# Decode rows of q and k first, their prompt rows as three fp32r products, cached scores among them

**Profiler page.** How to read it: one execution, slowest core, us unless ns; L and a number is a source line. 1 busy time by engine, 2 the same in 40 slices (tenths; PEclk the granted TensorE clock), 3 DMA queues, 4 the chain that set the end, 5 groups by cost and what they waited for, 6 DMA issues and landing times.

```text
span 1764.0 us, 22681 instructions
## 1 busy us (share of the span) xinstructions
PE 1696.8 (96%) x8446; PEld 1319.4 (75%) x8446; DVE 1183.1 (67%) x1522; ACT 824.0 (47%) x853; POOL 142.8 (8%) x138
## 2 busy tenths in 40 slices
PE   7999999999999999999999999999999999999993
PEld 4645487689999664648767888888888888888883
DVE  2687535354543367663524798988888888888895
ACT  1122211144442212221112677777777778777772
POOL 0530000000000063000003200000000000000000
PEclk9999999999999999999998999999999999999997
DMA  9656553855534535655385689999999999999992
GB/s 319 199 204 215 214 197 109 294 186 175 179 132 144 181 122 204 217 218 191 139 302 182 213 301 366 394 361 390 364 388 375 376 378 376 387 373 382 373 397 64
DMA packets 220720, 466.71 MB, mean 265 GB/s; under 512 B 11150, under 2 KB 50248, under 8 KB 220630
## 3 DMA queue, kind: packets, MB, share of 16 engines
q1 hardware_dynamic: 213446, 444.76, 69.6%
q0 software_dynamic: 4896, 16.77, 3.4%
q10 hardware_dynamic: 2304, 4.20, 0.6%
HBM read 447.10 MB, written 18.74 MB: 264 GB/s over the span
## 4 chain that ended last, share of the span: by engine, by line
PE 85%; DVE 7%; ACT 3%; issue 2%; DMA 2%; SPq 1%; ACTq 0%; DVEq 0%; POOLq 0%
PE bank L1227 83%; PE bank L1231 3%; DVE arena L2674 1%; DVE ring_low L2154 1%; ACT high L1778 1%; DMA out<-mem_rows 1%; DVE R L2288 0%; DMA y_rows<-arena,slot_row 0%; ACT arena L1842 0%; DVE st L2646 0%; DVE st L2567 0%; ACT SQ L1863 0%; SPq L730 0%; SPq L736 0%; DVE pair_in L2307 0%
## 5 line engine op out<-in xcount | busy, mean ns | idle before, releaser
L2154 DVE TENSOR_TENSOR ring_low<-ring,high 128x2048 fp32r<-128x2048 f32 x264 | 600.7, 2291 | 88.6 <-ACT high L1778 87.6
L1778 ACT ACTIVATE high<-ring 128x2048 fp32r<-128x2048 f32 x264 | 505.5, 1919 | 136.6 <-PE bank L1227 127.6
L1227 PE MATMUL bank<-high,xg_high 128*128 128x512 f32 x704 | 278.9, 396 | 4.4 <-DVE ring_low L2154 4.4
L1227 PE MATMUL bank<-ring_low,xg_high 128*128 128x512 f32 x704 | 275.1, 391 | 0.0
L1227 PE MATMUL bank<-high,xg_low 128*128 128x512 f32 x704 | 275.0, 391 | 0.0
L1227 PEld LDWEIGHTS bank<-high,xg_high 128*128 128x128 f32 x704 | 132.6, 188 | 34.9 <-DVE ring_low L2154 8.5
L1227 PEld LDWEIGHTS bank<-ring_low,xg_high 128*128 128x128 f32 x704 | 132.6, 188 | 28.3
L1227 PEld LDWEIGHTS bank<-high,xg_low 128*128 128x128 f32 x704 | 132.7, 189 | 26.3
L1842 ACT ACTIVATE arena<-bank 128x512 f32<-128x512 f32 (+3 forms) x89 | 43.1, 521 | 210.9 <-PE bank L1227 141.4
L1227 PE MATMUL bank<-high,he_high 128*128 128x512 f32 x352 | 139.1, 395 | 0.0
L1227 PE MATMUL bank<-ring_low,he_high 128*128 128x512 f32 x352 | 137.2, 390 | 0.0
(11 more groups left out here) (321 smaller groups left out, 2424.3 us busy)
## 6 DMA issues: line engine op xcount, KB each, us to landing
ring<-in_w_exp_gu SPq DMA_DIRECT2D x176, 1024.0 KB, 13.8
ring<-in_w_exp_down SPq DMA_DIRECT2D x40, 2048.0 KB, 15.8
ring<-in_w_in SPq DMA_DIRECT2D x12, 2048.0 KB, 11.6
ring<-in_w_ffn_gu SPq DMA_DIRECT2D x22, 1024.0 KB, 8.6
ring<-in_w_ckv SPq DMA_DIRECT2D x8, 2048.0 KB, 8.2
ring<-in_cache_mem_k SPq DMA_DIRECT2D x16, 1024.0 KB, 8.2
ring<-in_cache_mem_v SPq DMA_DIRECT2D x16, 1024.0 KB, 6.8
ring<-in_cache_attn_k SPq DMA_DIRECT2D x32, 256.0 KB, 4.2
```

Of the source, the lines that this page charges most:

```text
L1227: return M.matmul(out, lhsT, rhs, start=start, stop=stop)
L1778: S.activation(high_bufs[h % HIGH_BUFS][:], ring[:, s, j * HALF:(j + 1) * HALF], ACT.Copy).then_inc(split_high, 1)
L2154: V.tensor_tensor(ring_low[:, s, part], ring[:, s, part], high_bufs[h % HIGH_BUFS][:], ALU.subtract).then_inc(split_low, 1)
```

**Old kernel.**

- time before, median of 3 runs: 1769.95 us (1766.35 to 1770.01)
- the profiled execution's own time: 1765.79 us
- its span: 1764.0 us
- TensorE busy: 1696.8 us (96%)
- VectorE busy: 1183.1 us (67%)
- ScalarE busy: 824.0 us (47%)
- share of the chain that ended last: PE 85%, DVE 7%, ACT 3%
- granted TensorE clock, 26.1 to 41.6 us, and 41.6 to 58.8 us: 0.90, 1.00
- high part of 128x2048 weights on ScalarE, mean: 1.92 us
- decode rows of q split for the broadcast, on VectorE (two instructions): 0.41 and 1.63 us

**Reference program.**

```python
def _mixer(x, pos, k_pos, past_k, past_v, conv_prev, h0, layer, w_in, conv_w, ...):
    q, k, v, z, xbc, dt = jnp.split(x @ w_in, IN_SPLITS, axis=-1)   # x: rows x 1024, q and k: 512 columns each
    q = _rope(q.reshape(b, L, 2 * ATT_HEADS, ATT_QK_DIM), pos)
    k = _rope(k.reshape(b, L, 2 * ATT_HEADS, ATT_QK_DIM), pos)
    k_all = k if past_k is None else jnp.concatenate([past_k.astype(k.dtype), k], axis=1)
    ...
    att = _diff_attention(q, k_all, v_all, pos, k_pos, lam)
    xbc_pad = jnp.concatenate([conv_prev.astype(xbc.dtype), xbc], axis=1)
    conv = jax.nn.silu(conv_b + sum(xbc_pad[:, i:i + L] * conv_w[i] for i in range(CONV_WIDTH)))
    dt = jax.nn.softplus(dt + dt_bias)
    y, h_last = _ssd(xh, dt, a_head, bmat, cmat, h0)
    ...
    out = jnp.concatenate([att, y], axis=-1) @ w_out
```

**Patch.** The decode rows of q and k come first, then dt. Then the prompt rows of q, both row tiles at once, as three fp32r products: ScalarE makes the high part of x (`xq_high`) and of the weights (`tok_high_bufs`, halves of 128x2048), VectorE the low parts (`xq_low`, `ring_low`). For layer 1, q's high parts are made at the start of layer 0's last norm. Two broadcasts of decode rows of q follow, then the prompt rows of k with four broadcasts among them, then two more. VectorE takes the eight cached scores before the decays and the convolution. The pair of the decode rows of q has a buffer of its own. The cached keys are loaded ahead of the convolution's weights, and the transposes of the convolution's state (`scT`) come behind its third block. A PSUM group may now be finished in another order than it was opened (`finish_order`); the waits go by the order in which groups are finished.

```diff
...
@@ -197,17 +198,24 @@
             g.append(((l,) + name, by))
 
         for c in ("q", "k"):
-            for t in DECODE_FIRST:
-                add("V" if t == 2 else "A", "tok", c, t)
-                if c == "q" and t == DECODE_FIRST[0]:
-                    add("V", "dt")
+            add("V", "tok", c, 2)
+        add("V", "dt")
+        for c in ("q", "k"):
+            for t in range(2):
+                add("A", "tok", c, t)
+            if c == "q":
+                for b in range(2):
+                    add("V", "qb", b)
+            else:
+                for b in range(2, 8):
+                    add("V", "qb", b)
         add("V", "acs")
-        add("V", "scT")
         for m in range(8):
             add("V", "xbc", m)
-            add("V", "qb", m)
             if m == 0:
                 add("V", "dtb")
+            if m == 2:
+                add("V", "scT")
         for t in range(3):
             add("V" if t == 2 else "A", "tok", "v", t)
             if t == 1:
@@ -306,14 +314,25 @@
     return g
 
 
+def finish_order(groups):
+
+    names = [g for g, _ in groups]
+    for l in range(L):
+        for t in range(2):
+            names.remove((l, "tok", "k", t))
+        at = names.index((l, "qb", 5)) + 1
+        names[at:at] = [(l, "tok", "k", t) for t in range(2)]
+    return names
+
+
 def ring_chunks():
 
 
     c = [(("x",), 2, "pe", ("xin", 4)), (("mem",), 1, "pe", ("mem", 3))]
     for l in range(L):
         c += [((l, n), 1, "pe", (l, "tok", n, DECODE_FIRST[-1])) for n in ("q", "k")]
+        c += [((l, "K", i), 8, "v", (l, "qb", 4 * i + 3)) for i in range(2)]
         c += [((l, "xbc0"), 1, "pe", (l, "xbc", 3)), ((l, "xbc1"), 1, "pe", (l, "xbc", 7))]
-        c += [((l, "K", i), 8, "v", (l, "qb", 4 * i + 3)) for i in range(2)]
         c += [((l, n), 1, "pe", (l, "tok", n, 2)) for n in ("v", "z")]
         c += [((l, "state"), 1, "st", l)]
         c += [((l, "ckv", i), 1, "pe", (l, "mkv", 2 * i + 1)) for i in range(3)]
@@ -493,6 +512,11 @@
         pSx = sqf[0:64, 1024:1281]
         sbt = sqf[0:64, 2048:2112]
         pair_in = parts_in("pair_in", "SQ", 1536, [512])
+        pair_q = parts_in("pair_q", "arena", share + 512, [512])
+        tok_high_bufs = [parts_in("tok_high0", "arena", 3 * 1024, [HALF]),
+                         parts_in("tok_high1", "arena", share + 1024, [HALF])]
+        xq_high = parts_in("xq_high", "SQ", 0, [KT, T])
+        xq_low = parts_in("xq_low", "R", 0, [KT, T])
 
         mkT = carve(8 * 256, 0).rearrange("p (m n) -> p m n", m=8)
         qcT = carve(8 * T).rearrange("p (m n) -> p m n", m=8)
...
@@ -736,13 +767,12 @@
                         sp.dma_start(wdt[:, n], a["w_in"][n, :, 3072:3080].rearrange("(k p) n -> p k n", p=P)
                                      ).then_inc(small_landed, 16)
                     sp.dma_start(wr[:], a["w_router"][0].rearrange("(k p) n -> p k n", p=P)).then_inc(small_landed, 16)
-                for key, c0 in (("k", 512), ("xbc0", 2048), ("xbc1", 2560)):
-                    columns((l, key), w_in, c0)
+                columns((l, "k"), w_in, 512)
                 if l == 0:
                     sp.wait_ge(ptab_landed, 16)
                 for i in range(2):
                     pages((l, "K", i), a["cache_attn_k"][l], 4 * i)
-                for key, c0 in (("v", 1024), ("z", 1536)):
+                for key, c0 in (("xbc0", 2048), ("xbc1", 2560), ("v", 1024), ("z", 1536)):
                     columns((l, key), w_in, c0)
                 s = rg.claim(sp, (l, "state"))
                 sp.dma_start(ring[:, s, :].rearrange("p (j n) -> p j n", j=32),
...
@@ -924,6 +950,11 @@
                     step.done(G.tensor_tensor(w, x[:, :, 0, :], sin, ALU.mult))
                     G.tensor_tensor(o[:, :, 1, :], o[:, :, 1, :], w, ALU.add).then_inc(rope_ready.sem, 1)
                     rope_ready.wait(pool, l, i)
+                    if i == 0:
+
+                        passed(pool, (l, "tok", "k", 1))
+                        pool.dma_start(sc_in, a["state_conv"][l].rearrange("b i n -> (b i) n")
+                                       ).then_inc(conv_state_landed, 16)
                 for t in range(2):
                     store(o_kp[l, 0, t * P:(t + 1) * P].rearrange("t h d -> t (h d)"), qkr[:, t, 512:1024])
                 store(o_ks[l, :, 0].rearrange("b h d -> b (h d)"), qkr[0:8, 2, 512:1024])
@@ -1375,19 +1406,59 @@
                         last = mm(bk[:], memT[:, k, t * P:(t + 1) * P], w[:, k, :], k == 0, k == KT - 1)
                     full(last)
 
+                def cached_row(b):
+
+                    bk = turns.open(pe, (l, "qb", b))
+                    if b == 0:
+                        pair_ready.wait(pe, l)
+                    full(on_all(bk, b, pair_q))
+
+                def prompt_rows(c, between):
+
+                    s = rg.arrived(pe, (l, c))
+                    low = ring_low[:, s, :].rearrange("p (k n) -> p k n", k=KT)
+                    bks = [turns.open(pe, (l, "tok", c, t)) for t in range(2)]
+                    for j in range(2):
+                        pe.wait_ge(tok_high, tok_half(l, c, j) + 1)
+                        high = tok_high_bufs[j].rearrange("p (k n) -> p k n", k=4)
+                        for t in range(2):
+                            for kk in range(4):
+                                k = 4 * j + kk
+                                if c == "q" and t == 0:
+                                    xq_high_ready.wait(pe, l, k)
+                                mm(bks[t][:], xq_high[:, k, t * P:(t + 1) * P], high[:, kk, :], k == 0, False)
+                            for kk in range(4):
+                                k = 4 * j + kk
+                                if c == "q" and t == 0:
+                                    xq_low_ready.wait(pe, l, k)
+                                last = mm(bks[t][:], xq_low[:, k, t * P:(t + 1) * P], high[:, kk, :], False, False)
+                            if t:
+                                last.then_inc(tok_high_used, 1)
+                            if between:
+                                cached_row(2 + 2 * j + t)
+                    for t in range(2):
+                        for k in range(KT):
+                            if t == 0 and k % 4 == 0:
+                                pe.wait_ge(tok_low, tok_half(l, c, k // 4) + 1)
+                            last = mm(bks[t][:], xq_high[:, k, t * P:(t + 1) * P], low[:, k, :], False, k == KT - 1)
+                        full(last)
+
                 for c in ("q", "k"):
-                    for t in DECODE_FIRST:
-                        first = c == "q" and t == DECODE_FIRST[0]
-                        token_major(c, t, first)
-                        if first:
-                            pe.wait_ge(small_landed, 16 * 9)
-                            bk = turns.open(pe, (l, "dt"))
-                            for t, (t0, n) in enumerate(TILES):
-                                for k in range(KT):
-                                    mm(bk[0:n, 8 * t:8 * t + 8], xT[:, k, t0:t0 + n], wdt[:, l, k, :], k == 0, k == KT - 1)
-                            for k in range(KT):
-                                last = mm(bk[0:8, 24:32], wdt[:, l, k, :], xT[:, k, NP_TOK:T], k == 0, k == KT - 1)
-                            full(last)
+                    token_major(c, 2, c == "q")
+                pe.wait_ge(small_landed, 16 * 9)
+                bk = turns.open(pe, (l, "dt"))
+                for t, (t0, n) in enumerate(TILES):
+                    for k in range(KT):
+                        mm(bk[0:n, 8 * t:8 * t + 8], xT[:, k, t0:t0 + n], wdt[:, l, k, :], k == 0, k == KT - 1)
+                for k in range(KT):
+                    last = mm(bk[0:8, 24:32], wdt[:, l, k, :], xT[:, k, NP_TOK:T], k == 0, k == KT - 1)
+                full(last)
+                prompt_rows("q", False)
+                for b in range(2):
+                    cached_row(b)
+                prompt_rows("k", True)
+                for b in range(6, 8):
+                    cached_row(b)
 
                 bk = turns.open(pe, (l, "acs"))
                 da_ready.wait(pe, l)
@@ -1396,19 +1467,16 @@
                 for c in range(2):
                     last = mm(bk[:, 16 + 8 * c:24 + 8 * c], ones, da[:, 8 * c:8 * c + 8], True, True)
                 full(last)
-                bk = turns.open(pe, (l, "scT"))
-                pe.wait_ge(conv_state_landed, 16 * (l + 1))
-                for m in range(8):
-                    last = tr(bk[:, 24 * m:24 * m + 24], sc_in[:, m * P:(m + 1) * P], 24)
-                full(last)
 
                 for b in range(8):
                     w = slot((l, f"xbc{b // 4}")).rearrange("p (k n) -> p k n", k=KT)
                     block_of(w, (l, "xbc"), b, xT)
-                    bk = turns.open(pe, (l, "qb", b))
-                    if b == 0:
-                        pair_ready.wait(pe, l)
-                    full(on_all(bk, b, pair_in))
+                    if b == 2:
```

(120 more changed lines are left out.)

**Estimate beforehand.** Before the change TensorE bounds where it acts; then VectorE's chain and one load eat the 13 us saved. Layer 0 +5.5, layer 1 -0.2, norm +2 make about +7: 1776.5 us, 1766 to 1784 in 8 of 10 cases.

**Outcome.** Slower: a run takes 0.70% more time than it did.

| | before | after |
|---|---|---|
| median of 6 runs, us | 1768.61 (1766.35 to 1770.01) | 1781.14 (1776.38 to 1782.85) |
| ratio after to before, with 95% interval | | 1.0070 (1.0054 to 1.0086) |
| span of the profiled execution, us | 1764.0 | 1781.0 |
| PE / DVE / POOL busy, us | 1696.8 / 1183.1 / 142.8 | 1698.2 / 1227.4 / 159.7 |
| mean granted TensorE clock | 0.985 | 0.975 |

The change made the kernel 12.5 us slower (0.7%). The profiled execution of the changed kernel is its slowest (1782.85 us), and that of the kernel before (1765.79 us) is faster than the six of its median, so the stages of the two profiles differ by 17.0 us and not by 12.5.

The account below looks back on a forecast made before the run.

Parts of the forecast that it names:

- a chain on VectorE: Layer 0, VectorE: four low parts of 2.29 us, the pair, eight cached scores (20 us), only then the decays TensorE awaits.
- 5.5 us for layer 0: Layer 0: decay broadcast +7.4 us, less 2.4 as seven score broadcasts leave the convolution, plus 0.6 for transposes: about +5.5.
- The late load: Layer 0, TensorE: k's weights, issued at 19.8 us, land near 27.7; TensorE is free at 20.7: 7 us idle, once.
- The prediction's count along VectorE's work in layer 0: Layer 0: low parts end near 47, pair at 49, scores at 70, decay broadcast at 71.8 us, where it ended at 64.4.
- Layer 1: Layer 1, with its weights early: the same count gives 636.3 against 634.6 us, so -0.2 us net.
- The pair and the convolution: VectorE's pair takes 2 us; seven score broadcasts leaving the convolution give back 2.4 us, transposes put there cost 0.6.
- The norm: Layer 0's last norm: two high parts of q, 1.9 us each on ScalarE, stand ahead of its squares: about +2 us.
- The products: Prompt rows of q and k, TensorE: 5.3 against 7.0 us a tile, eight tiles giving back 13 us, eaten elsewhere.

**Why the prediction was right in direction and half of the size.**

The prediction said 7 us slower, because what three fp32r products save would be lost to one late load and to a chain on VectorE. The kernel became 12.5 us slower (1768.6 to 1781.1 us; ratio 1.0070, 1.0054 to 1.0086). The direction came from the right mechanism; the sum was made of 5.5 us for layer 0, -0.2 for layer 1 and 2 for a norm, and in the two profiled executions, which lie 17.0 us apart, these were 12.6, 4.4 and nothing. That the sum came within 6 us of the measured loss is in part luck: 2 us that did not exist stood in for some that were missed.

**The main cause** is the order of work on VectorE. TensorE stops for two small results: the split of q's decode rows into a high and a low part (the pair), and the decays. The change puts the pair behind four low parts of the weights, 2.29 us each, and the decays behind all eight cached scores, 2.6 us each. With the decays alone taken ahead of the scores the kernel took 1772.3 us, 8.8 less (7.6 by the ratios to the kernel before on the same chip). With the small products of dt ahead of k's decode rows in layer 0 and the decays early it took 1776.0 us, and with the pair made ahead of k's low parts as well 1767.1 us: 8.9 less than without this last edit, and a little faster than the kernel before (1770.0 us on the same chip; ratio 0.9973, 0.9956 to 0.9991). All products, loads and splits of the change are in that kernel; only places in the order of TensorE, ScalarE and VectorE differ.

**The late load.** Predicted: 7 us idle in layer 0, since k's weights are issued at 19.8 us and k's decode rows now come second. Measured: 8.16 us. But it was no loss of its own. With dt put back ahead of k's decode rows the wait fell to 2.1 us, the wait for the pair rose from 1.8 to 7.9 us, and the kernel took 1780.6 us, the same. Nor did it help once the decays were early (1776.0 us with it, 1772.3 without). Whether the load counts once the pair is early too was not tried.

**The step that was too small: when the chain starts and what the clock does.** The prediction's count along VectorE's work in layer 0 put the pair at 49 us and the end of the decays' broadcast at 71.8 us; they came at 54.9 and 78.9. It comes out so only with the decode rows of k and dt at their old durations. Behind the idle 8 us k's decode rows took 3.64 us and not 1.92, and dt 7.49 us and not 4.22. So dt ended at 39.6 us; at the old durations it would have been near 34.3 (28.17 + 1.92 + 4.22), and everything on VectorE behind it came 5 us later. With idle products in the wait the same decode rows took 1.92 us again, so their slowness comes from the idle time ahead of them. For dt that isn't settled: it took 7.49 us in one execution and 4.5 us in two others behind the same wait. From the pair to the end of the broadcast it then took 24.0 us and not 22.8.

**Layer 1.** Predicted: -0.2 us, measured +4.4 us from the decode rows to v. The prediction had the pair in VectorE's chain, but no wait of TensorE for it; the wait was 3.3 us, and the granted clock fell to half behind it: k's products in groups of four took 2.07 and 1.91 us for about 10 us, where 1.20 and 1.09 are usual. From the broadcast of the pair to the low products of k TensorE took 15.1 us; in the kernel with the pair made early, where there was no wait for it, the same work took 10.6. These 4.5 us are about what the layer lost. GpSimd and VectorE held each other up there, which the prediction did not count. Four small steps of dt on VectorE took 0.85 to 1.20 us each, where they had taken 0.18 or 0.19, and the four low parts behind them 11.1 us, where twice two undisturbed ones make 9.0. By an estimate from these rows that is 5 us, more than the wait. The last two of GpSimd's six operations took 3.3 and 3.2 us and not 1.25, but its rotation was done 4.3 us before VectorE came to the pair.

**The pair and the convolution.** Predicted: 2 us for the pair, and 1.8 us given back by the convolution without its score broadcasts. Measured: 1.1 us for the pair, with GpSimd no longer at work beside it, and 3.4 us given back in layer 1 (25.7 us from the broadcast of the decays to v, where it was 29.2). In layer 0 only 1.9 us came back, as the lower clock behind the wait for the decays took 1.5.

**The norm.** Predicted: +2 us for two high parts of q (3.7 us on ScalarE) ahead of the squares of layer 0's last norm. Measured: nothing. ScalarE began them at 590.14 us and had them done by 593.85, while VectorE's first centring began only at 593.70; the squares began 0.74 us behind it, as before (0.73).

**The products.** Predicted: 5.3 us for a tile in three products against 7.0, 13 us in all, with all of it eaten. Measured: four products every 0.93 us, 5.6 us for a tile. In the changed order but with the prompt rows of q and k in fp32 the kernel took 1790.4 us, so the three products did give 9.2 us; the order around them cost about 21 (1790.4 against 1769.1 us on the same chip). I had expected that kernel to be no slower than the changed one, and that was wrong. The profiled executions show only 3.9 of the 9.2 us in the two mixers; where the rest lies stays open.

Left open: how much of the whole is the clock, beyond the 4.5 us of layer 1. The mean granted clock of single executions of the changed kernel lay between 0.975 and 0.980, and their times between 1776.4 and 1782.9 us, the time shorter with the higher clock.

**What to carry to other kernels.**

When work moves onto a helper engine, write that engine's queue down in order and ask of each thing the bound engine waits for what now stands ahead of it. A small result that others wait for (a sum of decays, a split of eight rows) belongs ahead of the bulk work that nobody needs yet: here two such moves were worth about 8 and 9 us, while taking away the longest visible wait was worth nothing. After a wait of TensorE, cost the work behind it at half the clock too: here that happened behind most waits of 1.7 us and more.

**What the runs showed of the hardware.**

The granted clock fell behind short waits, and not always. In layer 1, waits for the pair of 3.3, 3.3, 2.8 and 1.7 us were each followed by groups of products at half the clock; with no wait there (in three kernels) there was none. In layer 0 waits of 1.8 and 1.2 us at the same place were not followed by it, waits of 7.9, 6.9 and 3.8 us were. Behind a wait of 1.3 us for the decays in layer 1 the next 32 instructions took 7.39 us in one kernel and 9.07 in another, though layer 1 is the same program in both. The clock was lower behind small products too, without a wait: in layer 1 of the kernel before, the 32 instructions that follow dt took 15.38 us at a granted clock of 0.91, and the next 32 of the same kind 14.00 at 1.00. The Trainium skill, "TensorE: Matmul & The Clock Gate", section "What's actually happening", says that "the default state is throttled, and activity releases the throttle", with levels of 1.2 and 2.4 GHz. The traces agree: granted were 0.50 and 1.00, and k's decode rows took 3.64 us behind an idle wait and 1.92 behind one filled with idle products.

VectorE and GpSimd hold each other up. A rotation step of GpSimd (two inputs in SBUF) took 1.25 us alone and 3.2 to 5.4 us beside VectorE's 128x2048 low parts, which also have two inputs in SBUF and took 2.29 us alone; in the other direction four low parts took 11.1 us and not 9.0, and steps of 0.18 or 0.19 us on VectorE, one of them with a single input, took 0.85 to 1.20 us beside the rotation. The Trainium skill, "SBUF — State Buffer", section "Who interferes with whom", says that a VectorE instruction with two SBUF inputs contends with a GpSimd instruction that reads SBUF, and calls the port pair that the two share "an exclusive lock". The trace agrees: 3.33 us is little less than 2.29 and 1.25 us one after the other, and 5.39 little less than 4.48 (two low parts in a row) and 1.25.
